# A decoder trunk on one core: squares carried from SBUF to SBUF in sixteen transfers, and a second input pair transposed at once

## The chip, the cores and the metric

The kernel runs on one core of a Trainium2 chip. The metric is the time of one execution on the device, in microseconds (us). Three executions of the kernel before took between 2108.84 and 2110.66 us, with a median of 2109.48 us. One more execution was profiled, and every row below comes from that one.

## The reference

The input is 256 tokens of 2048 features in float32. Two layers follow one another. Each is a token mixer (a gated recurrence in layer 0, block-sparse attention in layer 1) and then an MLP with squared ReLU; after each sub-layer comes a LayerNorm with a scaled residual. The part that the change touches is the MLP:

```
def _sqrelu_mlp(x, w1, w2):
    h = jax.nn.relu(x @ w1)
    return (h * h) @ w2
x = LayerNorm(alpha * x + _sqrelu_mlp(x, mlp_w1[layer], mlp_w2[layer]))
```

The weight w1 is 2048 x 8192 and w2 is 8192 x 2048. Everything is float32.

## The kernel before

**Tiling.** All weights are read once, in 743 blocks of 128 partitions x 1024 (256 rows of a weight by 512 columns, 512 KB). SP (SyncE) loads each block into one of four stages (`wst`). ACT writes its rounded high part into one of eight slots (`wh`, L738), DVE writes the low part (`wl`, L992), and PE multiplies both. Eight blocks make a turn of 512 output columns. The activations stand with features on the partitions, as a high and a low part, in `xin` (the input of a mixer or of w1) and in `hid` (the input of w2).

**The MLP.** The 8192 hidden features go in four slabs of 2048. For each slab there are four turns with w1 (t = 0 to 3), which leave the hidden values in PSUM with tokens on the partitions, and then four turns with w2, which read `hid`. So the 512 hidden columns of each w1 turn have to be squared and transposed. Features of turn 3 are the last quarter of `hid`, which w2's first turn reaches in its seventh block.

**The path of the squares before.** ACT takes the ReLU out of PSUM into `sqr` (L927). DVE multiplies it by PSUM (L1322) and raises `psum_free`. SP's `squares_out` waits for that, ahead of the third block of the turn after the next one in its own order, and sends four transfers (one for each 32 tokens of the 128 on the partitions) to a scratch tensor in DRAM, `by_quad` (L313). `squares_back`, ahead of the fourth block, waits until the four have landed and reads the scratch into `quad` in one transfer (L318). DVE transposes `quad` in blocks of 32 x 32 into `sq_t` (`turn_squares`, L1298). ACT writes the high part into `hid` (L915) and DVE the low part (L1304).

**The order on the engines.** Each engine works through its own list in order. A block's place in a turn is its offset; the splits of a turn run from offset START (9) to NEXT (17), of which LATE (14) to 16 come after the ReLU. On DVE the order at the end of a w1 turn is: the product of the squares, the low parts of offsets 14, 15 and 16, then (in slab 0 alone) the two operations of `prepare` (L1169, L1174), then the transposition, the low part of offset 17, and the low part of the squares. On ACT it is: the ReLU, the high parts of 14, 15, 16 and 17, then the high part of the squares. A high part can't be written until PE has finished the block that held its slot.

**The start.** SP loads the input in eight pairs of 128-feature chunks, mixed with the first weight blocks; ACT loads the first two weight blocks. PE first multiplies a tile of ones (`keep_warm`, L485), transposes pair 0 (`input_pair`, L470), multiplies ones again, and begins the first turn. Pair 1 is transposed inside that turn, after its first chunk (`opening`), and pair k from 2 on ahead of block k - 1.

Of the kernel before, what the change touches and what calls it, by code (L numbers as in the profile page):

```python
# [23 lines left out]
F32 = mybir.dt.float32  # L24
F32R = mybir.dt.float32r
ALU = mybir.AluOpType
# [60 lines left out]
def build_trunk(nc, x, ln_g, ln_b, mlp_w1, mlp_w2, rg_w_in, rg_conv_w, rg_conv_b, rg_gate_a_w,  # L87
                rg_gate_a_b, rg_gate_x_w, rg_gate_x_b, rg_lambda, rg_w_out, moba_w_qkv, moba_w_out,
                rope, out):
    with ExitStack() as ctx:  # L90
# [3 lines left out]
        def sem(name):  # L94
            return ctx.enter_context(nc.semaphore(name))
# [35 lines left out]
        sqr = f2[:, 0:1024].rearrange("p (a n) -> p a n", a=HALVES)  # L131
        quad = f2[:, 1024:2048].rearrange("p (b n) -> p b n", n=P)
# [48 lines left out]
        res_link = sem("res_link")  # L181
        prepped = sem("prepped")
        sq_relu = sem("sq_relu")
        sq_out = sem("sq_out")
        sq_back = sem("sq_back")
        sq_turned = sem("sq_turned")
        sq_hi = sem("sq_hi")
# [30 lines left out]
        out_done = sem("out_done")  # L218
        stored = sem("stored")

        by_quad = nc.dram_tensor("sq_by_quad", (P, HALVES * COLS), F32, kind="Internal").ap()

        def banks(half):
            return ps[:, 4 * half:4 * half + 4, :]
# [13 lines left out]
        def _(sp):  # L238
            def load_block(src, kb, b):

                slot = kb % STAGE
                if b is not None:
                    sp.wait_ge(wl_done, b - (STAGE - 1))
                sp.dma_start(wst[:, slot, :].rearrange("p (k n) -> p k n", k=KCH), src)\
                  .then_inc(stage_full[slot], 16)
# [59 lines left out]
            def load_mlp(layer, b0, sq0, free):  # L305
                w2 = mlp_w2[layer].rearrange("(s r) n -> s r n", r=D)
                to_quad = by_quad.rearrange("(q t) (a i n) -> i t a q n", q=GROUP, a=HALVES, n=P)

                def squares_out(s, t):

                    sp.wait_ge(psum_free, free + s * (2 * NG) + t + 1)
                    for i in range(GROUP):
                        sp.dma_start(to_quad[i], sqr[i * 32:(i + 1) * 32, :, :].rearrange("t a (q n) -> t a q n", n=P))\  # L313
                          .then_inc(sq_out, 16)

                def squares_back(s, t):
                    sp.wait_ge(sq_out, (sq0 + s * NG + t + 1) * (16 * GROUP))
                    sp.dma_start(quad, by_quad.rearrange("p (b n) -> p b n", n=P)).then_inc(sq_back, 16)  # L318

                def load_w2(s, t, b, also={}):  # L320
                    slab = sp.snap(s + 0)
                    col = sp.snap(t * COLS)
                    for kb in range(BLOCKS):
                        if kb in also:
                            also[kb]()
                        src = w2[bass.ds(slab, 1), kb // 2 * COLS:(kb // 2 + 1) * COLS, bass.ds(col, COLS)]
                        src = src.rearrange("s (p c) n -> p (s c) n", c=GROUP)
                        load_block(src[:, kb % 2 * KCH:(kb % 2 + 1) * KCH, :], kb, b + kb)

                with sp.Fori(0, SLABS) as s:  # L330
                    def squares(t):
                        return {2: lambda: squares_out(s, t), 3: lambda: squares_back(s, t)}
# [12 lines left out]
            load_mlp(0, B_MLP0, 0, T_MLP0)  # L345
# [7 lines left out]
            load_mlp(1, B_MLP1, SLABS * NG, T_MLP1)  # L353
# [32 lines left out]
        def _(pe):  # L386
            one_by_one = [(n, low) for n in range(GROUP) for low in range(2)]
            by_twos = [(n, low) for m in range(0, GROUP, 2) for low in range(2) for n in (m, m + 1)]

            def turn(src, half, b, ready, between={}, opening=None):  # L390

                dst = banks(half)
                for kb in range(BLOCKS):
                    if kb in between:
                        between[kb]()
                    pe.wait_ge(pair_ready, ready + (kb + 1))
                    if opening and kb == 0:
                        pe.wait_ge(first_lo, 1)  # L400
                    else:
                        pe.wait_ge(wl_done, b + kb + 1)
                    for c in range(kb * KCH, (kb + 1) * KCH):
                        if opening and c == 1:
                            opening()
# [75 lines left out]
            def keep_warm(times, warm_bank=3):  # L481


                for _ in range(times):
                    pe.matmul(ps[:, warm_bank, 0:P], ones[:, :], ones[:, :], start=True, stop=True)  # L485

            pe.wait_ge(consts, 4)
            keep_warm(3)
            input_pair(0)
            keep_warm(3)  # L490
            between = {k - 1: lambda k=k: input_pair(k) for k in range(2, BLOCKS)}
            turn(xin, 0, B_U, R_X, {**between, BLOCKS - 1: parameters}, opening=lambda: input_pair(1))
# [238 lines left out]
        def _(act):  # L731
# [8 lines left out]
            def splits(b, turn_no, lo=AHEAD, hi=AHEAD + BLOCKS):  # L740
                for off in range(lo, hi):
                    split_hi(b, turn_no, off)
# [169 lines left out]
            def mlp(b0, sq, n):  # L912
# [4 lines left out]
                def w1_turns(s):  # L917
                    for t in range(NG):
                        b, no = b0 + s * SLAB_BLOCKS + t * BLOCKS, b0 // BLOCKS + s * (2 * NG) + t
                        splits(b, no, START, START + 1)  # L920
                        if t:
                            squares_hi(s, t - 1)
                        splits(b, no, START + 1, LATE)
                        act.wait_ge(mm_done, b + BLOCKS)
                        if t:
                            act.wait_ge(sq_turned, sq + s * NG + t)
                        act.activation(sqr, banks(t % 2)[:, 0:HALVES, :], ACT.Relu).then_inc(sq_relu, 1)  # L927
                        splits(b, no, LATE, NEXT)

                def w2_turns(s, last):  # L930
                    for t in range(last):
# [17 lines left out]
                last_pair(out, out // BLOCKS, n)  # L949

            out_unit(B_RO, 0)
            mlp(B_MLP0, 0, 1)
            with act.Fori(0, NG // 2) as it:
                for j in range(2):
                    g = it * 2 + j
# [27 lines left out]
            mlp(B_MLP1, SLABS * NG, 3)  # L983


        @block.vector
        def _(dve):
# [306 lines left out]
            def mlp(b0, sq, free, n):  # L1294
                def turn_squares(s, t):

                    dve.wait_ge(sq_back, (sq + s * NG + t + 1) * 16)
                    dve.transpose(sq_t.rearrange("p c (b t) -> p b c t", t=32),  # L1298
                                  quad.rearrange("p b (r c) -> p b c r", c=GROUP)).then_inc(sq_turned, 1)

                def squares_lo(s, t):
                    rows = slice(t * GROUP, (t + 1) * GROUP)
# [10 lines left out]
                def w1_turns(s):  # L1313
                    for t in range(NG):
                        b = b0 + s * SLAB_BLOCKS + t * BLOCKS
                        if t:
                            with_squares(s, t - 1, b)
                        else:
                            splits(b, START, LATE)
                        dve.wait_ge(sq_relu, sq + s * NG + t + 1)  # L1320
# [136 lines left out]
```

## Time and profile before

| what | value |
|---|---|
| three executions, median (lowest to highest) | 2109.48 us (2108.84 to 2110.66) |
| the profiled execution, its own time | 2110.28 us |
| its span, from the first to the last instruction | 2108.5 us |
| PE busy | 2091.5 us |
| DVE, ACT busy | 1316.9, 975.1 us |
| mean granted TensorE clock | 0.999 of full speed |

The span is 1.78 us shorter than the time of the same execution. Lines of the program are written L422; PEld is PE's weight load, SPq and ACTq are the engines as they issue DMAs. A DMA's issue time is how long the issuing engine is held; its landing time counts from the issue to the arrival of the data.

### The profile page before, as it was taken

How to read it: one execution, taken by the hardware profiler on the slowest of the kernel's cores; microseconds unless marked ns; L12 is line 12 of the kernel's file. 1: busy time of each engine (PE TensorE's matmuls, PEld its weight loads, DVE VectorE, ACT ScalarE, POOL GpSimd, SP SyncE). 2: the span in 40 equal slices, each digit the busy share in tenths (PEclk: the TensorE clock that was granted, in tenths of full speed). 3: DMA queues.
4: the chain of work that ended last, by engine and by line, in shares of the span. 5: the costliest groups of instructions: out<-in, count | busy, mean ns of one | idle time of the engine just before them, and what ended most of it. 6: DMA issues, size and time to landing. Idle time of an engine off the chain costs nothing.

```text
span 2108.5 us, 28846 instructions
## 1 busy us (share of the span) xinstructions
PE 2091.5 (99%) x9914; PEld 1751.4 (83%) x9914; DVE 1316.9 (62%) x1246; ACT 975.1 (46%) x1140; POOL 21.3 (1%) x16
## 2 busy tenths in 40 slices
PE   9999999999999999999999999999999999999999
PEld 7898888888888888888988888888888888878887
DVE  5869666765655565565766666576755645555565
ACT  5596454443443443443644445354434434443442
POOL 0000010000000000000000000010000000000000
PEclk9999999999999999999999999999999999999999
DMA  7665757766766776675554556658766866766773
GB/s 243 190 204 187 238 180 250 248 201 197 242 219 184 242 229 195 204 253 166 190 187 161 164 169 228 201 191 255 233 199 203 256 198 190 250 198 225 241 229 100
DMA packets 249924, 439.68 MB, mean 209 GB/s; under 512 B 15056, under 2 KB 54224, under 8 KB 248816
## 3 DMA queue, kind: packets, MB, share of 16 engines
q1 hardware_dynamic: 248416, 432.79, 64.7%
q10 hardware_dynamic: 1424, 5.77, 0.7%
q8 instruction: 53, 0.87, 0.2%
q14 instruction: 31, 0.25, 0.0%
HBM read 419.63 MB, written 18.87 MB: 208 GB/s over the span
## 4 chain that ended last, share of the span: by engine, by line
PE 88%; DMA 4%; DVE 3%; issue 2%; ACT 2%; SPq 1%; ACTq 0%; DVEq 0%
PE ps L422 68%; PE ps L414 8%; PE ps L411 4%; DMA f<-sq_by_quad 2%; PE ps L707 1%; PE ps L706 1%; PE ps L705 1%; DMA sq_by_quad<-f 1%; DVE wl L992 1%; DVE gate L1066 1%; DMA wst<-in_rg_w_in_dram 1%; SPq L313 1%; ACT wh L738 1%; PE ps L552 1%; DVE f L1322 0%
## 5 line engine op out<-in xcount | busy, mean ns | idle before, releaser
L992 DVE TENSOR_TENSOR wl<-wst,wh 128x1024 fp32r<-128x1024 f32 x743 | 890.7, 1220 | 336.7 <-ACT wh L738 332.1
L738 ACT ACTIVATE wh<-wst 128x1024 fp32r<-128x1024 f32 x743 | 772.0, 1058 | 656.5 <-PE ps L422 416.1
L422 PE MATMUL ps<-wh,hid 128*128 128x512 f32 x2560 | 697.9, 390 | 5.9 <-DVE hid L1304 5.9
L422 PEld LDWEIGHTS ps<-wh,hid 128*128 128x128 f32 x2560 | 479.7, 188 | 107.9 <-issue 6.6
L422 PE MATMUL ps<-wh,xin 128*128 128x512 f32 x2048 | 548.9, 389 | 0.0
L422 PEld LDWEIGHTS ps<-wh,xin 128*128 128x128 f32 x2048 | 384.0, 188 | 79.3
L422 PE MATMUL ps<-wl,hid 128*128 128x512 f32 x1280 | 405.2, 390 | 0.0
L414 PE MATMUL ps<-xin,wh 128*128 128x512 f32 x960 | 332.4, 397 | 1.9 <-DVE wl L992 1.1
L422 PE MATMUL ps<-wl,xin 128*128 128x512 f32 x1024 | 315.2, 389 | 0.0
L422 PEld LDWEIGHTS ps<-wl,hid 128*128 128x128 f32 x1280 | 240.6, 188 | 50.2
L411 PE MATMUL ps<-xin,wl 128*128 128x256 f32 x960 | 257.3, 278 | 0.0
L422 PEld LDWEIGHTS ps<-wl,xin 128*128 128x128 f32 x1024 | 192.2, 188 | 40.0
L414 PEld LDWEIGHTS ps<-xin,wh 128*128 128x128 f32 x960 | 176.5, 189 | 39.1 <-issue 1.5
L411 PEld LDWEIGHTS ps<-xin,wl 128*128 128x128 f32 x960 | 181.0, 189 | 5.5
L1298 DVE STREAM_TRANSPOSE f<-f 128x1024 f32<-128x1024 f32 x32 | 63.9, 1997 | 189.3 <-DMA f<-sq_by_quad 189.3
L915 ACT ACTIVATE hid<-f 128x1024 fp32r<-128x1024 f32 x32 | 34.0, 1063 | 243.8 <-DVE f L1298 243.8
L1182 DVE TENSOR_TENSOR f<-f,ps 128x1024 f32<-128x1024 f32 x36 | 44.0, 1221 | 95.2 <-PE ps L422 95.2
L1322 DVE TENSOR_TENSOR f<-f,ps 128x1024 f32<-128x1024 f32 x32 | 39.1, 1221 | 43.3 <-ACT f L927 43.0
L927 ACT ACTIVATE f<-ps 128x1024 f32<-128x1024 f32 x32 | 32.8, 1026 | 48.9 <-PE ps L422 48.9
L705 PE MATMUL ps<-wh,xin 128*128 128x512 f32 x128 | 50.6, 395 | 0.0
L707 PE MATMUL ps<-wl,xin 128*128 128x512 f32 x128 | 49.8, 389 | 0.0
L706 PE MATMUL ps<-wh,xin 128*128 128x512 f32 x128 | 49.8, 389 | 0.0
(138 smaller groups left out, 835.9 us busy)
## 6 DMA issues: line engine op xcount, KB each, us to landing
wst<-in_mlp_w_dram SPq DMA_DIRECT2D x512, 512.0 KB, 4.1
wst<-in_moba_w_qkv_dram SPq DMA_DIRECT2D x96, 512.0 KB, 4.6
wst<-in_rg_w_in_dram SPq DMA_DIRECT2D x62, 512.0 KB, 4.3
wst<-in_rg_w_out_dram SPq DMA_DIRECT2D x32, 512.0 KB, 4.7
sq_by_quad<-f SPq DMA_DIRECT2D x128, 128.0 KB, 2.9
f<-sq_by_quad SPq DMA_DIRECT2D x32, 512.0 KB, 5.1
wst<-in_moba_w_out_dram SPq DMA_DIRECT2D x32, 512.0 KB, 4.5
f<-in_x_dram SPq DMA_DIRECT2D x8, 256.0 KB, 6.3
```

The source lines that it names most:

```text
L411: mm = pe.matmul(dst[:, n, 0:T], wl[:, s, w], src[:, c, 0, :], start=False, stop=(c == NC - 1))
L414: pe.matmul(dst[:, n, :], wh[:, s, w], src[:, c, :, :], start=(c == 0), stop=False)
L422: return pe.matmul(banks(half)[:, a, :], src[:, c, part, a * P:(a + 1) * P], (wl if low else wh)[:, s, w], start=(c == 0 and part + low == 0),
L705: pe.matmul(X[:, a, :], xin[:, c, 0, tok], wh[:, s, w], start=(c == 0), stop=False)
L706: pe.matmul(X[:, a, :], xin[:, c, 1, tok], wh[:, s, w], start=False, stop=False)
L707: mm = pe.matmul(X[:, a, :], xin[:, c, 0, tok], wl[:, s, w], start=False, stop=(c == NC - 1))
L738: act.activation(wh[:, off % SPLITS, :], wst[:, slot, :], ACT.Copy).then_inc(wh_done, 1)
L915: act.activation(hid[:, t * GROUP:(t + 1) * GROUP, 0, :], sq_t, ACT.Copy).then_inc(sq_hi, 1)
L992: dve.tensor_tensor(wl[:, off % SPLITS, :], wst[:, off % STAGE, :], wh[:, off % SPLITS, :], ALU.subtract).then_inc(wl_done, 1)
L1182: dve.tensor_tensor(res[:, :, cols], res[:, :, cols], banks(half)[:, 0:HALVES, :], ALU.add)\
L1298: dve.transpose(sq_t.rearrange("p c (b t) -> p b c t", t=32), quad.rearrange("p b (r c) -> p b c r", c=GROUP)).then_inc(sq_turned, 1)
L1322: dve.tensor_tensor(sqr, sqr, banks(t % 2)[:, 0:HALVES, :], ALU.mult).then_inc(psum_free, 1)
```

## The change

The path of the squares loses the scratch in DRAM. ACT writes the ReLU in two operations (one for each 128 tokens) into a `sqr` whose columns are reordered, so that each 32 x 256 piece is contiguous on its partition. DVE squares `sqr` by itself and no longer reads PSUM. Sixteen transfers of 32 partitions x 1 KB take the pieces from `sqr` to `quad`, eight issued by SP at the place of `squares_out`, and eight by ACT after the high part of offset 14, behind a new wait of ACT for `psum_free`. `squares_back` and its wait on SP go. The transposition of DVE waits for all sixteen and reads `quad` along contiguous columns. Since the hidden features now stand in `hid` in their natural order, w2's rows are loaded in that order too. At the start, `keep_warm` multiplies five times instead of three ahead of pair 0, and pair 1 is transposed before the first turn instead of inside it.

```diff
-                def squares_back(s, t):
-                    sp.wait_ge(sq_out, (sq0 + s * NG + t + 1) * (16 * GROUP))
-                    sp.dma_start(quad, by_quad.rearrange("p (b n) -> p b n", n=P)).then_inc(sq_back, 16)
+                    for i in range(2):
+                        for q in range(GROUP):
+                            sp.dma_start(quad[q * 32:(q + 1) * 32, i, :], sqr[i * 32:(i + 1) * 32, q, :])\
+                              .then_inc(sq_back, 16)
...
-                        src = w2[bass.ds(slab, 1), kb // 2 * COLS:(kb // 2 + 1) * COLS, bass.ds(col, COLS)]
-                        src = src.rearrange("s (p c) n -> p (s c) n", c=GROUP)
+                        src = w2[bass.ds(slab, 1), kb * KCH * P:(kb + 1) * KCH * P, bass.ds(col, COLS)]
+                        load_block(src.rearrange("s (k p) n -> p (s k) n", p=P), kb, b + kb)
...
-            keep_warm(3)
+            keep_warm(5)
             input_pair(0)
             keep_warm(3)
+            input_pair(1)
...
-                        act.activation(sqr, banks(t % 2)[:, 0:HALVES, :], ACT.Relu).then_inc(sq_relu, 1)
-                        splits(b, no, LATE, NEXT)
+                        for a in range(HALVES):
+                            by_part = sqr.rearrange("p q (c a r) -> p a c q r", c=GROUP, a=HALVES)[:, a]
+                            by_col = banks(t % 2)[:, a, :].rearrange("p (c q r) -> p c q r", c=GROUP, q=GROUP)
+                            act.activation(by_part, by_col, ACT.Relu).then_inc(sq_relu, 1)
+                        splits(b, no, LATE, LATE + 1)
+                        act.wait_ge(psum_free, free + s * (2 * NG) + t + 1)
+                        for i in range(2, GROUP):
+                            for q in range(GROUP):
+                                act.dma_start(quad[q * 32:(q + 1) * 32, i, :], sqr[i * 32:(i + 1) * 32, q, :])\
+                                   .then_inc(sq_back, 16)
+                        splits(b, no, LATE + 1, NEXT)
...
-                    dve.wait_ge(sq_back, (sq + s * NG + t + 1) * 16)
-                    dve.transpose(sq_t.rearrange("p c (b t) -> p b c t", t=32),
-                                  quad.rearrange("p b (r c) -> p b c r", c=GROUP)).then_inc(sq_turned, 1)
+                    dve.wait_ge(sq_back, (sq + s * NG + t + 1) * (16 * GROUP * GROUP))
+                    dve.transpose(sq_t.rearrange("p c (a i t) -> p i (c a) t", a=HALVES, t=32),
+                                  quad.rearrange("p i (b r) -> p i b r", r=32)).then_inc(sq_turned, 1)
...
-                        dve.tensor_tensor(sqr, sqr, banks(t % 2)[:, 0:HALVES, :], ALU.mult).then_inc(psum_free, 1)
+                        dve.tensor_tensor(sqr, sqr, sqr, ALU.mult).then_inc(psum_free, 1)
```

## Rows read from the trace of the kernel before

**Rows 1.** The page, busy time of each engine (share of the span) and instructions.

```profile
PE 2091.5 (99%) x9914; PEld 1751.4 (83%) x9914; DVE 1316.9 (62%) x1246; ACT 975.1 (46%) x1140; POOL 21.3 (1%) x16
```

**Rows 2.** The waits of PE: us in total, times, longest.

```profile
PE ps L422 <- DVE hid L1304: 5.9, 7, 2.1
...
PE ps L470 <- DMA f<-in_x_dram: 1.1, 1, 1.1
```

**Rows 3.** The chain in one slab's passage to w2: start us, us, what.

```profile
920.06 1.04 ACT f L927
921.12 1.23 DVE f L1322
...
924.31 2.78 DMA sq_by_quad<-f
...
927.11 5.13 DMA f<-sq_by_quad
...
932.27 0.04 DVE f L1298
...
935.46 1.24 DVE hid L1304
```

**Rows 4.** PE's timeline, two of seven restarts: slab 0, and the passage of Rows 3.

```profile
412.68 1.19 PE L422 MATMUL ps<-wh,hid 128*128 128x512 f32 x4 [1.24 <-DVE hid L1304]
```

```profile
936.74 1.20 PE L422 MATMUL ps<-wh,hid 128*128 128x512 f32 x4 [0.40 <-DVE hid L1304]
```

**Rows 5.** DVE's timeline, passage of slab 0: the first of `prepare`'s two operations.

```profile
404.35 1.22 DVE L1169 SCALAR_TENSOR_TENSOR f<-f,gate 128x1024 f32<-128x1024 f32 x1
```

**Rows 6.** ACT's timeline behind the ReLU of Rows 3: two high parts.

```profile
920.98 2.00 ACT L738 ACTIVATE wh<-wst 128x1024 fp32r<-128x1024 f32 x2
```

**Rows 7.** Issues of DMAs by line: ns lowest/median/highest, first and last start; L313's landing.

```profile
L313 SPq DMA_DIRECT2D sq_by_quad<-f x128: 585/611/1783, 333.3 to 2014.3; - x128
...
DMA to landing us min/median/max: 2.4/2.9/5.2
```

```profile
L897 ACTq DMA_DIRECT2D out_dram<-f x2: 350/352/353, 2102.8 to 2104.9; - x2
```

```profile
L273 SPq DMA_DIRECT2D ropet<-in_rope_dram x1: 1357/1357/1357, 25.4 to 25.4; - x1
```

**Rows 8.** Groups of instructions by shape: busy us, mean ns of one, idle before.

```profile
L1298 DVE STREAM_TRANSPOSE f<-f 128x1024 f32<-128x1024 f32 x32 | 63.9, 1997 | 189.3 <-DMA f<-sq_by_quad 189.3
```

```profile
L895 ACT ACTIVATE f<-ps 128x512 f32<-128x512 f32 x2 | 1.2, 598 | 1.5 <-PE ps L623 1.5
```

**Rows 9.** The start: PE's timeline, then stretches with PE's busy time (matmuls), PEclk, DMA.

```profile
7.96 1.19 PE L414 MATMUL ps<-xin,wh 128*128 128x512 f32 x2 [0.82 <-DVE wl L1014]
...
10.66 1.05 PE L470 MATMUL ps<-ident,f 128*128 128x128 f32 x4
11.37 0.89 PE L414 MATMUL ps<-xin,wh 128*128 128x512 f32 x2
...
13.03 0.60 PE L470 MATMUL ps<-ident,f 128*128 128x128 f32 x4
14.70 0.47 PE L414 MATMUL ps<-xin,wh 128*128 128x512 f32 x1 [1.07 <-DVE wl L992]
```

```profile
8.00:10.70 2.70, 2.70 (x9) 1.00 1.07 385
...
14.70:17.60 2.90, 2.90 (x16) 1.00 0.62 192
```

**Rows 10.** Landings: the input's second pair, issued at 1.3 us; ACT's block 1.

```profile
L261 SPq DMA_DIRECT2D f<-in_x_dram x1: 478/478/478, 1.3 to 1.3; - x1
DMA to landing us min/median/max: 5.9/5.9/5.9
```

```profile
L752 ACTq DMA_DIRECT2D wst<-in_rg_w_in_dram x1: 457/457/457, 1.7 to 1.7; - x1
...
DMA to landing us min/median/max: 7.4/7.4/7.4
```

More of the change, by code:

```diff
@@ L130, in build_trunk @@
         rot = f3[:, 3072:4096].rearrange("p (c t) -> p c t", t=T)
-        sqr = f2[:, 0:1024].rearrange("p (a n) -> p a n", a=HALVES)
-        quad = f2[:, 1024:2048].rearrange("p (b n) -> p b n", n=P)
+        sqr = f2[:, 0:1024].rearrange("p (q n) -> p q n", q=GROUP)
+        quad = f2[:, 1024:2048].rearrange("p (i n) -> p i n", i=GROUP)
         sq_t = f2[:, 2048:3072].rearrange("p (c t) -> p c t", t=T)
@@ L183, in build_trunk @@
         sq_relu = sem("sq_relu")
-        sq_out = sem("sq_out")
         sq_back = sem("sq_back")
@@ L219, in build_trunk @@
         stored = sem("stored")
-        by_quad = nc.dram_tensor("sq_by_quad", (P, HALVES * COLS), F32, kind="Internal").ap()
         def banks(half):
@@ L303, in load_rows, with load_mlp @@
                       .then_inc(rows_loaded, 16)
-            def load_mlp(layer, b0, sq0, free):
+            def load_mlp(layer, b0, free):
                 w2 = mlp_w2[layer].rearrange("(s r) n -> s r n", r=D)
-                to_quad = by_quad.rearrange("(q t) (a i n) -> i t a q n", q=GROUP, a=HALVES, n=P)
                 def squares_out(s, t):
                     sp.wait_ge(psum_free, free + s * (2 * NG) + t + 1)
-                    for i in range(GROUP):
-                        sp.dma_start(to_quad[i], sqr[i * 32:(i + 1) * 32, :, :].rearrange("t a (q n) -> t a q n", n=P))\
-                          .then_inc(sq_out, 16)
-                def squares_back(s, t):
-                    sp.wait_ge(sq_out, (sq0 + s * NG + t + 1) * (16 * GROUP))
-                    sp.dma_start(quad, by_quad.rearrange("p (b n) -> p b n", n=P)).then_inc(sq_back, 16)
+                    for i in range(2):
+                        for q in range(GROUP):
+                            sp.dma_start(quad[q * 32:(q + 1) * 32, i, :], sqr[i * 32:(i + 1) * 32, q, :])\
+                              .then_inc(sq_back, 16)
                 def load_w2(s, t, b, also={}):
@@ L325, in load_w2 @@
                             also[kb]()
-                        src = w2[bass.ds(slab, 1), kb // 2 * COLS:(kb // 2 + 1) * COLS, bass.ds(col, COLS)]
-                        src = src.rearrange("s (p c) n -> p (s c) n", c=GROUP)
-                        load_block(src[:, kb % 2 * KCH:(kb % 2 + 1) * KCH, :], kb, b + kb)
+                        src = w2[bass.ds(slab, 1), kb * KCH * P:(kb + 1) * KCH * P, bass.ds(col, COLS)]
+                        load_block(src.rearrange("s (k p) n -> p (s k) n", p=P), kb, b + kb)
                 with sp.Fori(0, SLABS) as s:
                     def squares(t):
-                        return {2: lambda: squares_out(s, t), 3: lambda: squares_back(s, t)}
+                        return {2: lambda: squares_out(s, t)}
                     with sp.Fori(0, 2) as t:
@@ L344, in _ @@
             load_rows(0)
-            load_mlp(0, B_MLP0, 0, T_MLP0)
+            load_mlp(0, B_MLP0, T_MLP0)
             with sp.Fori(0, NG) as g:
@@ L352, in _ @@
                 load_turn(moba_w_out[0], t * COLS, B_MO + t * BLOCKS)
-            load_mlp(1, B_MLP1, SLABS * NG, T_MLP1)
+            load_mlp(1, B_MLP1, T_MLP1)
             for h in range(HALVES):
@@ L388, in _, with turn @@
             by_twos = [(n, low) for m in range(0, GROUP, 2) for low in range(2) for n in (m, m + 1)]
-            def turn(src, half, b, ready, between={}, opening=None):
+            def turn(src, half, b, ready, between={}, halved=False):
                 dst = banks(half)
@@ L398, in turn @@
                     pe.wait_ge(pair_ready, ready + (kb + 1))
-                    if opening and kb == 0:
+                    if halved and kb == 0:
                         pe.wait_ge(first_lo, 1)
@@ L403, in turn @@
                     for c in range(kb * KCH, (kb + 1) * KCH):
-                        if opening and c == 1:
-                            opening()
+                        if halved and c == 1:
                             pe.wait_ge(wl_done, 1)
@@ L487, in _ @@
             pe.wait_ge(consts, 4)
-            keep_warm(3)
+            keep_warm(5)
             input_pair(0)
             keep_warm(3)
+            input_pair(1)
             between = {k - 1: lambda k=k: input_pair(k) for k in range(2, BLOCKS)}
-            turn(xin, 0, B_U, R_X, {**between, BLOCKS - 1: parameters}, opening=lambda: input_pair(1))
+            turn(xin, 0, B_U, R_X, {**between, BLOCKS - 1: parameters}, halved=True)
             pe.wait_ge(prm_ready, 1)
@@ L910, in out_unit, with mlp @@
                 last_pair(b0 + 2 * BLOCKS, b0 // BLOCKS + 2, n)
-            def mlp(b0, sq, n):
+            def mlp(b0, sq, free, n):
                 def squares_hi(s, t):
@@ L951, in _ @@
             out_unit(B_RO, 0)
-            mlp(B_MLP0, 0, 1)
+            mlp(B_MLP0, 0, T_MLP0, 1)
             with act.Fori(0, NG // 2) as it:
@@ L982, in _ @@
             out_unit(B_MO, 2)
-            mlp(B_MLP1, SLABS * NG, 3)
+            mlp(B_MLP1, SLABS * NG, T_MLP1, 3)
         @block.vector
@@ L1319, in w1_turns @@
                             splits(b, START, LATE)
-                        dve.wait_ge(sq_relu, sq + s * NG + t + 1)
-                        dve.tensor_tensor(sqr, sqr, banks(t % 2)[:, 0:HALVES, :], ALU.mult).then_inc(psum_free, 1)
+                        dve.wait_ge(sq_relu, (sq + s * NG + t + 1) * HALVES)
+                        dve.tensor_tensor(sqr, sqr, sqr, ALU.mult).then_inc(psum_free, 1)
                         splits(b, LATE, NEXT)
```

## The prediction

> **What bounds the kernel now.** I read the page's busy times first, then PE's waits, then the chain through one passage from w1 to w2, then the timelines of the start. The reader is to see that PE is the bound: it is busy for 2091.5 of 2108.5 us [rows 1], so that no edit here can win more than PE's waits. The matmuls themselves don't change. Of the waits in the change's reach one recurs, for the low part of the squares, L1304: 5.9 us in 7 waits [rows 2]. There are eight passages (four slabs, two layers). One of the seven waits stands in slab 0 (1.24 us [rows 4]); the other six, in slabs 1 to 3, share 4.7 us. The rest is at the start: 1.1 us for the input's first pair [rows 2], 0.82 and 1.07 us around the first turn [rows 9].
>
> **The deadline at a passage.** I count from the start of the ReLU, which follows w1's last matmul. PE can work through w2's first six blocks before it needs the squares; in the passage shown it runs dry at 936.74 - 0.40 = 936.34 us [rows 4], and the ReLU began at 920.06 us [rows 3]. So the low part has 16.3 us. It came at 935.46 + 1.24 = 936.70, or 16.6 us. In that chain the ReLU takes 1.06, the product 1.25, three issues 1.96 (0.65 us each), the last transfer out 2.8 and the one back 5.15 us, and the stretch from the transposition's start to the low part's end 936.70 - 932.27 = 4.4 us [rows 3].
>
> **The new path, in order.** Call e the spacing of issues on one queue.
> - ReLU in two halves of 0.6 us each [rows 8]: 1.2. The product of the same size as before: 1.25. So the issues begin at 2.45.
> - ACT has done the high part of offset 14 by about then (it started right behind the ReLU, two of them took 2.0 us [rows 6]); it now waits for the product and issues eight transfers until 2.45 + 8e. SP issues its eight in the same time.
> - Queued behind them on ACT are the high parts of offsets 15 and 16 (2.0 us [rows 6]), and DVE's low part of 16, 1.25 with the handover (its size is that of the product), stands ahead of the transposition. DVE is therefore free at 5.7 + 8e. The blocks for PE themselves are in no danger: offset 15 is multiplied seven blocks later, and six blocks take the 16.3 us above.
> - The last transfer is issued at 2.45 + 7e. Transfers by L313 landed 2.4 to 5.2 us after their issue, 2.9 in the median [rows 7], also when the next one was issued 0.65 us behind. With that median they have landed at 5.35 + 7e, ahead of DVE; a landing has to take over 3.3 us + e before it counts.
> - The stretch of 4.4 us follows. The low part ends at 10.1 + 8e, and in slab 0 by `prepare`'s two operations later, 2 x 1.23 [rows 5], at 12.6 + 8e.
>
> **The price of an issue.** The trace shows no transfer of this shape. Bounds: 0.35 us for a plain transfer from ACT's queue over 128 partitions, 1.36 us for the only one of 32 rows into 32 partitions (`ropet`) [rows 7]. Between them stands L313, which reads the same 32 partitions of `sqr`: 0.61 us [rows 7]. It has eight pieces for each partition where the new ones have one, so I take a little less, 0.56, and e = 0.60 with the gap. Then the low part ends at 14.9 us in slabs 1 to 3: no wait, with 1.4 us to spare, and the 4.7 us are won. In slab 0 it ends at 17.4: 1.1 us of wait in each layer, 2.2 instead of 1.24, a loss of 1.0. At e = 0.39 the waits of slab 0 go too (12.6 + 3.1 = 15.7); at 0.65 they are 1.5 each.
>
> **The transposition.** It takes 1997 ns [rows 8], where the product of the same 1024 columns takes 1.23 us [rows 3]. It reads every fourth column now and contiguous ones after. Bounds are 1.2 and 2.0 us; I take 1.6, which makes slab 0's waits 0.7 each, 1.4 in sum. The Trainium skill (SBUF — State Buffer, Door 1: The DMA port swizzle) says that accesses that stay in one 16-byte line run at full bandwidth and each that crosses into a new line pays. Every fourth float32 is a new line each time. By that page the transposition falls to about 1.2 us, an estimate, and slab 0's waits to 0.3 each; by the row as it stands they stay at 1.1. The gain at the passages, by my terms, is 5.9 - 1.4 = 4.5 us, with 2.9 (e = 0.65, 2.0 us) and 5.9 as its ends.
>
> **Costed at nothing.** In the other 24 turns the same path runs, but `hid` isn't read before the slab's w2: PE has no wait there and gets none while ACT keeps up. ACT's list for a turn is eight high parts, the ReLU, the squares' high part and eight issues, about 8.5 + 1.2 + 1.1 + 4.8 = 15.6 us of eight blocks' 21.8 (16.3 / 6 x 8); this cover is gone from e = 1.4 on. SP's loads behind the issues (offset 18) start about 2.5 us later than behind four issues, for a block that PE reaches ten blocks after the ReLU. `squares_back` and its wait on SP held loads and go. w2's rows come in other order but with the same piece size: 0.
>
> **The start.** Two more multiplications of ones, of two matmuls each, at the start's pace of about 0.3 us [rows 9], fill the 1.1 us in which PE waits for the input [rows 2]: 0, at most 0.1. Pair 1 lands at 1.3 + 5.9 = 7.2 us [rows 10], when the second set of ones is about done; transposing it takes up to 1.05 us [rows 9], so that the first turn starts at 8.1 to 8.3 instead of 7.96. It saves 11.37 - 10.66 = 0.7 us inside the turn. The first block then ends at 8.2 + (13.03 - 7.96 - 0.7) = 12.6, pair 2 takes to 13.1, and block 1 starts there instead of at 14.70. It is ready for that: block 1 lands at 1.7 + 7.4 = 9.1 [rows 10], and its high and low part (1.0 and 1.25) are done at 11.4. Gain 1.6 us. The other end: PE's pace was 0.30 us a matmul from 8.0 to 10.7 us and 0.18 after 14.7 [rows 9]. That is the pace of the lower of the two clocks, 1.2 GHz, though the granted clock of both stretches reads 1.00; ahead of it PE had been idle twice. If PE without these gaps is fast from 8 us on, block 1 starts at 11.5, when it is ready: gain 3.2 us. I take 2.0, nearer to the row.
>
> **Sum.** 4.5 + 2.0 = 6.5 us off the profiled execution's 2110.28 gives 2103.8; the median of the runs lies 0.8 lower, so 2103.0 for the runs. The forecast's own range is 2100.4 (5.9 + 3.2) (off the runs' 2109.5) to 2105.0 (2.9 + 1.6).
>
> **The rivals.**
> - ACT's issues become the wait (slower). The price at which it decides: six passages wait by 8e - 6.2, two by 8e - 3.7; with the 7.5 us won (5.9 + 1.6) this is even at e = 0.81. With 1.36 us an issue, e = 1.40: 6 x 5.0 + 2 x 7.5 = 45 us of waits, 2110 + 45 - 7.5 = 2148 us. For it speaks `ropet`'s row; against it the 128 issues of L313, with a median of 0.61. Chance 0.09.
> - The transfers land as late as the scratch did (no change). Behind weight loads on the same queue L313 took up to 5.2 us; sixteen small ones together may take that or more. At landings near 5 us, the slabs 1 to 3 still just escape, above it the old waits return and only the start's 1.6 remains: 2107.9. Chance 0.16.
> - The start's gain is eaten before it arrives (by late loads in the first 100 us): 2109.5 - 4.5 = 2105.0 with the passages as forecast, 2106.6 with their low end. Chance 0.09, half of it within 0.2%.
> - A small transfer pays its fixed time alone, one after another: eight landings of 2.4 us put the transposition at 21.7, the low part at 26, ten us late at eight passages, 2180 us. The Trainium skill (DMA: Bandwidth & Descriptors, Rules for kernel authors) speaks for large transfers, since small ones pay mostly overhead. By that rule this rival follows only if the overheads don't overlap; the trace has four of L313 0.65 us apart, each landing 2.4 us or more after its own issue, which is overlap. Chance 0.01.
>
> **Chances.** 0.2%, or 4.2 us, is about what a measurement of this kernel can tell from no change; faster means under 2105.3. The forecast has 0.65; with half of the third rival, 0.69 faster; 0.21 the same; 0.10 slower. The range 2100.2 to 2110.5 takes in the forecast and the cases of no gain, and leaves out the slow ones and half of the extremes.
>
> **What would show it.** Right: no wait of PE for L1304 in slabs 1 to 3 and under 1.5 us in each slab 0; issues of 0.4 to 0.65 us on both queues; the transposition waiting for ACT's work rather than for a DMA; block 1 starting near 13 us. Wrong: a PE wait for L1304 longer than 2 us, issues of more than 0.8 us, or landings above 5 us. The transposition's mean tells which of 1.2 and 2.0 holds.

## The result, and the profile after

The kernel after takes 2099.49 us in the median of five executions (2099.15 to 2101.41), the one before 2109.48 us in the five timed beside it (2105.60 to 2116.34). The ratio is 0.9948, 95% interval 0.9934 to 0.9963: 10.0 us faster. The forecast was 2103.0 us with a range from 2100.2, so the sign held, and the time came 0.7 us below the range. Six executions on another occasion (e10 below) gave 2100.63 us against 2109.41, ratio 0.9958 [0.9945, 0.9971]; that median lies inside the range, 0.4 us from its lower end.

The profiled execution of after took 2101.41 us, the longest of its five, with a span of 2099.6; that of before 2110.28, with a span of 2108.5. The two traces differ by 8.9 us, and these are what rows can account for.

PE's waits after (what for: us in total, times, longest), against [rows 2], and then the two restarts from PE's timeline, against [rows 4]:

```profile
PE ps L414 <- DVE hid L1306: 2.3, 2, 1.2
```

```profile
410.55 1.19 PE L414 MATMUL ps<-wh,hid 128*128 128x512 f32 x4 [1.04 <-DVE hid L1306]
...
1496.54 1.19 PE L414 MATMUL ps<-wh,hid 128*128 128x512 f32 x4 [1.25 <-DVE hid L1306]
```

Seven waits for the low part of the squares have become two: one in slab 0 of each layer, none in slabs 1 to 3. The chain that ended last through the passage of slab 0 in layer 0 (start us, us, what), against [rows 3], shows the new path:

```profile
393.72 0.60 ACT f L923
...
394.34 1.24 DVE f L1324
...
395.60 0.52 ACTq L928
...
400.28 0.61 ACTq L928
...
400.99 1.07 ACT wh L731
...
403.23 1.22 DVE wl L994
404.45 1.14 DVE f L1171
...
406.76 1.24 DVE f L1300
...
409.19 1.24 DVE hid L1306
```

ReLU, product, eight issues from ACT, the high and low part queued behind them, `prepare`, the transposition, the low part of the squares. No transfer stands in it: the transposition follows DVE's own work. In slab 1, without `prepare`, ACT's and DVE's timelines read:

```profile
568.65 1.09 ACT L923 ACTIVATE f<-ps 128x512 f32<-128x512 f32 x2 [3.09 <-PE ps L414]
...
571.03 5.30 ACTq L928 DMA_DIRECT2D f<-f  x8
```

```profile
579.80 1.24 DVE L1300 STREAM_TRANSPOSE f<-f 128x1024 f32<-128x1024 f32 x1
...
582.23 1.23 DVE L1306 TENSOR_TENSOR hid<-f,hid 128x1024 fp32r<-128x1024 f32 x1
```

The low part ends 582.23 + 1.23 - 568.65 = 14.8 us after the ReLU's start, ahead of the deadline of 16.3. The prices behind it, against [rows 7] and [rows 8]: issues by line (ns lowest, median, highest; then landing in us), and the transposition's group (busy us, mean ns, idle before):

```profile
L311 SPq DMA_DIRECT2D f<-f x256: 512/592/1708, 331.9 to 2010.4; - x128
...
DMA to landing us min/median/max: 1.8/1.8/4.2
```

```profile
L928 ACTq DMA_DIRECT2D f<-f x256: 514/613/1642, 331.9 to 2010.7; - x128
...
DMA to landing us min/median/max: 1.8/1.9/4.4
```

```profile
L1300 DVE STREAM_TRANSPOSE f<-f 128x1024 f32<-128x1024 f32 x32 | 39.6, 1237 | 0.0
```

The start, PE's timeline, against [rows 9]:

```profile
7.44 0.66 PE L462 MATMUL ps<-ident,f 128*128 128x128 f32 x4 [0.55 <-DMA f<-in_x_dram]
7.85 0.71 PE L406 MATMUL ps<-xin,wh 128*128 128x512 f32 x2
...
10.73 0.60 PE L462 MATMUL ps<-ident,f 128*128 128x128 f32 x4
12.61 0.47 PE L406 MATMUL ps<-xin,wh 128*128 128x512 f32 x1 [1.28 <-DVE wl L994]
```

The first block takes 2.9 us, where it and pair 1 took 5.1 before (7.96 to 13.03); then PE waits 1.28 us for block 1, whose transfer landed 8.4 us after its issue (7.4 before [rows 10]).

**Where the 8.9 us are.** ACT's ReLU begins when PE has ended a turn with w1, so its start is a clock for PE's progress. From the ReLU of the last w1 turn of a slab to the first of the next slab PE does the same work each time: four turns with w2, one with w1. In ACT's timelines of before, then of after, around slab 2 of layer 1:

```profile
1832.02 1.03 ACT L927 ACTIVATE f<-ps 128x1024 f32<-128x1024 f32 x1 [0.59 <-PE ps L422]
1944.79 1.03 ACT L927 ACTIVATE f<-ps 128x1024 f32<-128x1024 f32 x1 [4.32 <-PE ps L422]
```

```profile
1828.70 1.09 ACT L923 ACTIVATE f<-ps 128x512 f32<-128x512 f32 x2 [2.84 <-PE ps L414]
1937.50 1.09 ACT L923 ACTIVATE f<-ps 128x512 f32<-128x512 f32 x2 [4.32 <-PE ps L414]
```

That is 112.77 us before and 108.80 after. All six such stretches, with the wait of PE inside each:

| layer, slab | before, us | wait in it | after, us | wait in it |
|---|---|---|---|---|
| 0, 0 | 110.33 | 1.24 | 110.15 | 1.04 |
| 0, 1 | 109.32 | 0.23 | 108.80 | none |
| 0, 2 | 109.41 | 0.30 | 108.80 | none |
| 1, 0 | 109.11 | none shown | 110.33 | 1.25 |
| 1, 1 | 109.38 | 0.30 | 108.80 | none |
| 1, 2 | 112.77 | 2.08 | 108.80 | none |

Without a wait a stretch takes 108.80 us. With one it takes the wait and 0.28 to 0.31 us more: a restart has its own price. (The profile models the ends of PE's matmuls, so a wait as it shows it need not begin where the loss begins; the 0.3 us are what the time between two ReLUs grows by beyond that wait.) Slab 0 of layer 1 paid it before with no wait long enough to show (109.11). And the stretch with 2.08 us is longer by another 112.77 - 108.80 - 2.08 - 0.29 = 1.60 us. The stretches behind that restart (columns: us, busy time and instructions of PE, PEld, DVE, ACT, POOL, then PEclk, DMA share, GB/s) say why:

```profile
1852.00:1854.00 2.00, 2.00 (x6) 1.52 (x6) 1.82 (x3) 1.06 (x1) 0.00 (x0) 0.50 0.61 170
1854.00:1856.00 2.00, 2.00 (x9) 1.59 (x8) 1.06 (x1) 0.70 (x1) 0.00 (x0) 0.76 0.98 357
1856.00:1858.00 2.00, 2.00 (x10) 1.65 (x9) 0.25 (x1) 0.61 (x2) 0.00 (x0) 1.00 0.88 284
```

After the wait the granted clock fell to 0.50, the level of 1.2 GHz, and 2 us held 6 matmuls instead of 10. So the eight passages of before cost 5.9 us of waits, 8 x 0.3 of restarts and 1.6 of clock, 9.9 us; those of after 2.3 + 2 x 0.3 = 2.9. The difference of 7.0 and the start's 1.9 (the ReLU ahead of the first passage begins at 393.22 instead of 395.16) are the 8.9 us. The last slab of each layer has no next slab and isn't in the table; from its ReLU on, to the next layer's passage and to the end, the two traces differ by 0.7 and 1.6 us, which are its waits of before, 0.40 and 1.33 us, and a restart each.

### The profile page after: what moved, and what is told of

Read it like the earlier page. It is cut to its first block, busy times and chain, and to the rows that moved or that the text cites. A ratio compares the mean times of both kernels' runs of the same rounds, so it can differ in the third digit from the quotient of the medians.

```text
span 2099.6 us, 29218 instructions
## 1 busy us (share of the span) xinstructions
PE 2086.8 (99%) x9918; PEld 1749.7 (83%) x9918; DVE 1291.7 (62%) x1246; ACT 977.5 (47%) x1172; POOL 21.3 (1%) x16
## 4 chain that ended last, share of the span: by engine, by line
PE 97%; DVE 1%; ACT 1%; ACTq 1%; issue 1%; DMA 0%; DVEq 0%
PE ps L414 73%; PE ps L406 11%; PE ps L403 5%; PE ps L700 1%; PE ps L699 1%; PE ps L698 1%; PE ps L545 1%; ACTq L928 0%; DMA wst<-in_rg_w_in_dram 0%; PE ps L713 0%; PE ps L583 0%; PE ps L688 0%; PE ps L510 0%; PE ps L512 0%; PE ps L586 0%
## 5 line engine op out<-in xcount | busy, mean ns | idle before, releaser
L1184 DVE TENSOR_TENSOR f<-f,ps 128x1024 f32<-128x1024 f32 x36 | 44.0, 1221 | 94.1 <-PE ps L414 94.1
L1324 DVE TENSOR_TENSOR f<-f 128x1024 f32<-128x1024 f32 x32 | 39.2, 1225 | 85.7 <-ACT f L923 85.6
L923 ACT ACTIVATE f<-ps 128x512 f32<-128x512 f32 x64 | 34.7, 595 | 90.2 <-PE ps L414 90.2
L1306 DVE TENSOR_TENSOR hid<-f,hid 128x1024 fp32r<-128x1024 f32 x32 | 39.2, 1225 | 3.0
```

Of the source, the lines that this page charges most:

```text
L923: act.activation(by_part, by_col, ACT.Relu).then_inc(sq_relu, 1)
L1184: dve.tensor_tensor(res[:, :, cols], res[:, :, cols], banks(half)[:, 0:HALVES, :], ALU.add)\
L1306: dve.tensor_tensor(hid[:, rows, 1, :], sq_t, hid[:, rows, 0, :], ALU.subtract)\
L1324: dve.tensor_tensor(sqr, sqr, sqr, ALU.mult).then_inc(psum_free, 1)
```

## The experiments

**e1 and e2: the two halves of the change, each alone.** e1 is the kernel before with the start of after, e2 the kernel after with the start of before.

```
-            keep_warm(3)
+            keep_warm(5)
             input_pair(0)
             keep_warm(3)
+            input_pair(1)
...
-            turn(xin, 0, B_U, R_X, {...}, opening=lambda: input_pair(1))
+            turn(xin, 0, B_U, R_X, {...}, halved=True)
```

> The kernel before with the edits of the start alone (five and three multiplications of ones, pair 1 transposed ahead of the first turn). The changed kernel won 10.0 us where 6.5 were forecast; its trace has block 1 start at 12.6 instead of 14.7 us. Theory A (the surplus comes from the passages, where each wait of PE costs more than its own length): block 1 starts at 12.6 again, the gain stays at 2.1 us through the whole run, 2107.4 us, and PE's waits for L1304 stay at 5 to 6 us in sum. Rival B (the start gives more than its profile shows, since other executions start faster): 2104 us or less.

> The changed kernel with the start of before. Theory A: PE's waits for the squares fall from 5.9 to 2.3 us (slab 0 of each layer alone), and with them go five refills of about 0.25 us and the stretch at the lower clock behind the longest wait (1.6 us): a gain of 6.5 to 8, 2101.5 to 2103 us, though the waits themselves explain only 3.6. Rival B: only the 3.6 of the waits, 2105.9 us. Rival C (less traffic on the DMA queues speeds everything): the spacing of matmuls in undisturbed stretches of the MLP falls below that of before, and the gain is spread evenly over the slabs instead of sitting at the passages.

e1: 2107.06 us (2103.53 to 2112.90, 12 executions) against 2109.55, ratio 0.9991 [0.9979, 1.0004]. This interval takes in no change at all: in the times, the start's gain isn't clear of the spread that the old path brings. The trace shows it: block 1 starts at 11.68 us instead of 14.70, where Theory A had 12.6, and the ReLU ahead of the first passage begins at 392.15 instead of 395.16, 3.0 us earlier. PE's waits for the squares have nearly the sum of before:

```profile
11.68 0.48 PE L413 MATMUL ps<-xin,wh 128*128 128x512 f32 x1 [0.28 <-DVE wl L992]
```

```profile
PE ps L421 <- DVE hid L1304: 5.2, 7, 2.0
```

One by one they differ: in the passage of [rows 3] PE waits 0.40 us in before and 2.00 in e1.

e2: 2104.5 us (2103.79 to 2105.22, 12), ratio 0.9973 [0.9964, 0.9982], with the two waits of after, 2.3 us. By the medians the start alone is worth 2.5 us, which is not clear of noise, and the squares alone 5.0: 7.5 of the 10.0, and the rest is not assigned. The 5.0 lie between Theory A (6.5 to 8) and Rival B (3.6), so both missed. Rival C falls: in before, after and e2 alike a turn of w1 between two ReLUs takes 21.76 us, and the gain sits at the passages. e2's spread is 1.4 us where that of before is 11 (2106.44 to 2117.41) and e1's 9.4: with the old path the waits change from execution to execution. In e2's trace all its stretches from ReLU to ReLU are those of after to 0.01 us, but the stretch with the attention of layer 1, code that no edit touches, takes 1.2 us longer than in after's first trace; e10 and e11 take that up. The profiled executions of before and e2 differ by 5.6 us (2110.28 against 2104.70), and without these 1.2 us by 6.8, about the 7.0 of the passages.

**e3: `prepare` behind the squares.** In slab 0 the next layer's token groups are prepared after the low part of the squares instead of ahead of the transposition.

```
-                    prepare(n - 1, t)
-                    w2_turn(0, t, b)
+                    if t:
+                        prepare(n - 1, t)
+                    w2_turn(0, t, b, lambda: prepare(n - 1, 0))
```

> The changed kernel with the first pair of operations of prepare in slab 0 moved behind the low part of the squares on DVE. My step says that they alone make slab 0 late (2.45 us ahead of the transposition, for waits of 1.04 and 1.25 us): the two waits vanish, 2.3 us and two refills, 2096.5 to 2097.2 us. Rival: the place of the wait only moves (the addition into the residual is late, or a weight's low part), 2099.5 us as before the edit.

2097.7 us (2097.47 to 2098.89), ratio 0.9943 [0.9928, 0.9958], 0.5 us above the forecast's 2097.2; its trace has the longer attention of layer 1 too. PE's waits have no row for the squares left, and every stretch of the table is 108.80 us. So it is `prepare` that made slab 0 miss the deadline, and each of the two waits was worth its length and a restart: 110.15 and 110.33 fall to 108.80, 2.9 us in sum.

**e4: all sixteen issues from SP.** ACT issues none, SP all.

```
-                    for i in range(2):
+                    for i in range(GROUP):
...
-                        act.wait_ge(psum_free, free + s * (2 * NG) + t + 1)
-                        for i in range(2, GROUP): ... act.dma_start(quad[...], sqr[...])
```

> The changed kernel with all sixteen transfers issued by SP, none by ACT. If the spacing of issues is what sets the path (0.65 us each, landing 1.8 us after the issue), the last is issued at 2.45 + 15 x 0.65 = 12.2 us after the ReLU began and lands at 14.0, the low part ends at 17.7, and PE waits about 1.4 us at all eight passages: 11 us instead of 2.3, 2108 to 2111 us, back at the time of before. Rival (ACT's share is not needed, the transfers pile up on the same DMA engines anyway): 2099 to 2101 us.

2140.42 us (2135.53 to 2144.48), ratio 1.0152 [1.0130, 1.0173]: the sign of the theory, at several times its size. From the waits of PE, SP's timeline, and ACT's waits:

```profile
PE ps L414 <- DVE hid L1300: 26.4, 8, 6.6
```

```profile
393.36 5.77 SPq L242 DMA_DIRECT2D wst<-in_mlp_w_dram  x4
399.76 10.06 SPq L311 DMA_DIRECT2D f<-f  x16
410.08 1.62 SPq L242 DMA_DIRECT2D wst<-in_mlp_w_dram  x3
```

```profile
ACT wh L731 <- DMA wst<-in_mlp_w_dram: 186.3, 252, 3.9
```

In after, SP's loads behind its eight issues in the same passage:

```profile
400.83 11.25 SPq L242 DMA_DIRECT2D wst<-in_mlp_w_dram  x5
```

Sixteen issues take 10.06 us one after another, each transfer still landing about 1.9 us after its own issue (the median). What the expectation left out stands behind them on SP: the loads of weights, which go on at 410.08 us, where after has them at 400.83. ACT then waits 186.3 us for these blocks (97.1 in after), its own list reaches the ReLU late (397.24 us in this passage, with no idle time of ACT ahead of it; 393.22 in after, behind a wait for PE), and the chain begins with that delay. The waits of PE, 1.61 to 6.56 us, also bring five falls of the granted clock, which the last section lists. The issue's time is thus not only a step of the path but a stop for all that is queued behind it.

**e5: the transposition with a stride.** The transposition reads with a step again, and writes as in after. The step is not the old one, though the expectation takes it for that: a piece of `quad` has 256 columns here, so `(r b)` with r = 32 reads every eighth column, a step of 32 bytes, where before read every fourth, a step of 16. This part of the computation is changed, since the squares' columns come out in another order.

```
-                                  quad.rearrange("p i (b r) -> p i b r", r=32))
+                                  quad.rearrange("p i (r b) -> p i b r", r=32))
```

> The kernel after, whose one transposition of the squares reads its source with a step of 16 bytes, as the one of the kernel before does, instead of in lines of 128 bytes; the columns of the squares come out in another order, so this part of the computation is changed. Theory (the step makes the difference of 1997 ns to 1237 ns): the transposition takes 1.95 to 2.05 us, TensorE waits 0.76 us longer at slab 0 of each layer (1.8 and 2.0 us instead of 1.04 and 1.25), slabs 1 to 3 keep a slack of 0.7 us and do not wait; 2099.49 + 1.5 to 1.9 = 2101 to 2101.5 us, or up to 3 us more if the clock falls behind a wait of 2 us. Rival (the old transposition was longer because of the layout of what it wrote, or because of the scratch): 1.24 us again and 2099.5 us.

2105.06 us (2101.85 to 2106.62, 10), ratio 0.9983 [0.9974, 0.9993]. The group, and two restarts on PE's timeline:

```profile
L1300 DVE STREAM_TRANSPOSE f<-f 128x1024 f32<-128x1024 f32 x32 | 68.0, 2124 | 0.3 <-DMA f<-f 0.3
```

```profile
411.23 1.19 PE L414 MATMUL ps<-wh,hid 128*128 128x512 f32 x4 [1.94 <-DVE hid L1306]
...
1498.07 1.18 PE L414 MATMUL ps<-wh,hid 128*128 128x512 f32 x4 [2.15 <-DVE hid L1306]
```

The stride alone makes 1237 ns into 2124, and the waits grow by these 0.9 us. That a step of 16 bytes costs the 1997 ns of before is not shown by itself, since before also wrote in another order; but the rival, for which the stride costs nothing, falls. The median grew by 5.6 us, more than the 1.5 to 1.9 expected and the 3 more for a fall of the clock; the profiled execution by 4.0 (2105.37 against 2101.41). Behind 411.23 the granted clock stayed at 1.00; behind 1498.07 it fell to 0.50, and that stretch takes 112.88 us: 108.80 + 2.15 + 0.29, and 1.64 for the clock. There is also a new wait of 0.51 us at 2022.75, in the last passage, where ACT's eight issues took 6.34 us instead of 5.3 (6.17 in the same place in after, which has no wait there). Two times 0.9, 1.64 and this wait with its restart make 4.2, about the profiled difference; the rest of the median's growth stays open.

**e6 and e7: waits of a chosen length.** Two, then four transpositions of the same size into spare columns, ahead of the last one of slabs 1 to 3.

```
                 def turn_squares(s, t, more=0):
...
+                    for k in range(more):
+                        spare = f3[:, k * 1024:(k + 1) * 1024]...
+                        dve.transpose(spare..., quad.rearrange("p i (b r) -> p i b r", r=32))
```

> The kernel after with two more transpositions of the same size, into columns that are spare, ahead of the one of the squares in slabs 1 to 3 of each layer (six passages): 2.4 us of work of VectorE against a slack of 1.46 us. Theory (a wait of TensorE costs its length and about 0.25 us of refill, and one of under 1.6 us leaves the granted clock at 1.00): six waits of 0.8 to 1.0 us, and 6 x (0.9 + 0.25) = 7 us; 2106 to 2107 us. Rival 1 (a wait costs its length alone): 5.4 us, 2104.9 us. Rival 2 (each wait drops the clock, 1.6 us each): 2116 us.

> The same with four more transpositions: 4.7 us of work of VectorE against the slack of 1.46 us. Theory (a wait of over 2 us costs its length, the refill, and 1.6 us where the granted clock falls to 0.50 behind it): six waits of 3.2 us, 6 x (3.2 + 0.25) = 20.7 us, and up to 6 x 1.6 = 9.6 us for the clock; 2124 to 2130 us, with rows of a granted clock of 0.50 behind most of the six. Rival (length alone): 19.2 us, 2118.7 us, and a granted clock of 1.00 throughout.

e6: 2107.89 us (2107.41 to 2110.16), 8.4 above after's first median and 7.3 above e10's, where 7 was forecast; e7: 2132.06 us (2128.29 to 2135.04), 32.6 and 31.4 above, and 2 above the end of its forecast. Restarts of slab 1 in layer 0, in e6 and then in e7, where slab 3 is shown too:

```profile
584.65 1.19 PE L414 MATMUL ps<-wh,hid 128*128 128x512 f32 x4 [0.91 <-DVE hid L1310]
```

```profile
586.68 1.18 PE L414 MATMUL ps<-wh,hid 128*128 128x512 f32 x4 [3.16 <-DVE hid L1310]
...
944.71 1.21 PE L414 MATMUL ps<-wh,hid 128*128 128x512 f32 x4 [3.08 <-DVE hid L1310]
```

e6's four stretches with a wait of 0.91 or 0.92 take 109.99 to 110.01 us: 108.80, the wait, and 0.28 to 0.30. That is the restart by itself, and "length alone" falls. e7's waits of 3.16 us make stretches of 113.89, 113.66, 113.87 and 112.24 us, which is 1.64, 1.41, 1.62 and 0 beyond wait and restart. The stretches of e7 behind 586.68 and behind 944.71 show both cases in the clock (third column from the end):

```profile
586.68:588.68 2.00, 2.00 (x8) 1.60 (x9) 2.00 (x2) 1.39 (x2) 0.00 (x0) 0.84 0.71 244
588.68:590.68 2.00, 2.00 (x6) 1.62 (x5) 1.60 (x3) 1.06 (x1) 0.00 (x0) 0.50 0.82 215
...
944.71:946.71 2.00, 2.00 (x9) 1.63 (x10) 2.00 (x2) 1.47 (x2) 0.00 (x0) 1.00 0.78 243
946.71:948.71 2.00, 2.00 (x10) 1.67 (x9) 1.69 (x3) 1.06 (x1) 0.00 (x0) 1.00 0.67 199
```

In the profiled execution four of six waits ended in a lower clock. That execution is the shortest of its four; the median above it fits more of them, but no rows of the others show that.

**e8 and e9: block 1 earlier.** SP waits for the second input pair before its first load of weights, so that block 1 on ACT's queue meets less traffic; e9 adds this to e3.

```
+                if kb == 2:
+                    sp.wait_ge(x_loaded[1], 16)
```

> The kernel after with SP waiting for the second input pair ahead of its own first load of a block of weights, so that block 1, which ScalarE's queue loads, shares the transfer engines with less. Theory (what is left of the start's gain hangs on when block 1 lands): its load lands in 4 to 6 us instead of 8.4, the first group of block 1 starts at 11.0 to 11.7 us instead of 12.61, and the time is 2098.5 to 2099.2 us, with less spread from run to run. Rival (the blocks behind it, held back, come later than TensorE wants them): TensorE waits at block 2 or 3 instead, and the time is 2099.5 us or up to 2 us more.

> The kernel after with both edits: the next layer's token groups prepared behind the last squares of slab 0 instead of ahead of them, and SP's first weight load held until the second input pair has landed. Theory (the two act at places that don't meet, and the second bought nothing in the median): no wait of TensorE for the squares, block 1 starts at 11 to 11.5 us, 2097.2 to 2097.8 us. Rival (the held load pays once the slab-0 waits are gone): 2096.5 us or less.

Block 1 landed 7.0 us after its issue instead of 8.4, and PE's timeline in e8 has no wait there:

```profile
10.80 0.60 PE L464 MATMUL ps<-ident,f 128*128 128x128 f32 x4
11.20 0.47 PE L408 MATMUL ps<-xin,wh 128*128 128x512 f32 x1
```

In the profile that is worth 1.1 us (span 2098.5 against 2099.6), but the medians don't move: e8 2099.47 us (2099.14 to 2100.26) against after's 2099.49, where 2098.5 to 2099.2 was expected, and e9 2097.55 us (2097.02 to 2097.78) against e3's 2097.7. So e8's theory missed; e9's, which had the second edit at nothing, came out. The executions of after that were not profiled took 1.3 to 2.3 us less than the profiled one; that they had block 1 in time already is a likely reason, but it is argued and not shown.

**e10 and e11: the same kernels once more.** after and e2, not edited.

> The kernel after, not edited, for a second profiled execution beside the first. Theory (how long block 1 waits is a matter of the single execution, in which its load lands between 7.5 and 10.2 us): block 1 starts at 11.2 to 12.6 us, the two waits for the squares are again 1.04 and 1.25 us to 0.05 us, a group of pairs of the attention in the second layer takes 73.25 us, and the granted clock is 1.00 behind every wait; median 2099.3 to 2099.8 us. Rival (the first profile caught the usual course): block 1 at 12.6 us again.

> The kernel with the change of the squares alone, not edited, for a second profiled execution. Theory (the groups of pairs of the second layer that took 73.64 us instead of 73.25 in the first profile fell into a slower pace of TensorE by the chance of their start, as two of three groups do in one execution of the kernel with four more transpositions): the groups take 73.25 us, or some of them do, and the time is 1 to 1.6 us below 2104.5 us. Rival (the kernel's order of instructions sets the pace): 73.64 us in every group again, and 2104.5 us.

e10: block 1 starts at 12.38 us, the waits are 1.06 and 1.26. The groups of the attention took 73.64 us, where the first trace of the same kernel has 73.25; between the ReLUs on either side that is 1.2 us, about the difference of the two medians; that the executions without a profile had the same pace is not shown. e11: 2104.47 us, 73.64 again. So both expectations failed on the pace. The kernel's order of instructions doesn't set it: one kernel shows both paces in two executions, and e7 both within one (73.27 for the first group, 73.64 for the next two). Nor does the chip: e1 to e8 ran on one and e9 to e11 on another, and each shows both (e2 and e8, e10 and e9). Chance at the start of an execution is neither shown nor excluded. The matmuls of the attention's projections show the two paces, over the same group in after and in e10 (busy us, mean ns):

```profile
L406 PE MATMUL ps<-xin,wh 128*128 128x512 f32 x128 | 44.0, 394 | 0.0
L403 PE MATMUL ps<-xin,wl 128*128 128x256 f32 x128 | 34.2, 277 | 0.0
```

```profile
L406 PE MATMUL ps<-xin,wh 128*128 128x512 f32 x128 | 44.4, 397 | 0.0
L403 PE MATMUL ps<-xin,wl 128*128 128x256 f32 x128 | 34.4, 279 | 0.0
```

Both at a granted clock of 1.00. What sets this pace stays open. With it the sums close: e3, whose trace has the longer pace, lies 2.9 us below e10, as the two slab-0 passages say.

## Where the prediction was right, and which step of it failed

- **The path.** Right in order, place and end: no wait in slabs 1 to 3, one in each slab 0, the transposition behind ACT's work and not behind a transfer. An issue cost 5.29 / 8 = 0.66 us on ACT and 0.62 on SP, against 0.60. The low part ended 14.8 us after the ReLU (forecast 14.9 less the 0.4 of a shorter transposition), in slab 0 17.2 and 17.4 (forecast 17.0).
- **The transposition.** 1237 ns against the 1.6 taken. The Trainium skill (SBUF — State Buffer, Door 1: The DMA port swizzle), whose 16-byte lines gave an estimate of 1.2, agrees with the row. e5 shows that a stride makes it longer, 2124 ns at a step of eight floats; for the old step of four there is only the 1997 ns of before. That saved 0.4 us more in each slab 0 than was taken, and the dearer issues took it back (8 x 0.06 us): waits of 1.04 and 1.25 us, 2.3 in sum, where 1.4 was forecast. This term was 0.9 too good.
- **The step that failed** is the premise that "no edit here can win more than PE's waits", and the sum that follows from it at the passages, "5.9 - 1.4 = 4.5 us": it priced a wait of PE by its length alone. Measured, the passages gave 7.0 us while the waits for the squares fell by only 3.6 (5.9 - 2.3). PE's busy time, which the premise took as fixed, fell itself, from 2091.5 to 2086.8 us over the whole span. At the passages the other 3.4 are time in which PE counts as busy: six restarts fewer at 0.3 us (1.8; before paid for one without a wait to show), and 1.6 for the lower clock behind one wait of 2.08 us. e6 shows the restart by itself, e5 and e7 the price of the clock. The rows for it were there before: [rows 2] gave the 2.1 as the longest wait, and the clock behind it could have been read.
- **The start.** 2.0 forecast; 1.9 between the two traces and 3.0 in e1's trace (2.5 in e1's median, not clear of noise). It came by the other way than the one preferred: the first turn began at 7.85 us instead of 8.1 to 8.3, PE ran block 0 in 2.9 us, or 0.18 us a matmul, as the end of 3.2 us said, with one wait of 0.55 us ahead of it in place of two of 1.06 and 0.82, and then waited 1.28 us for block 1. The time of the transfer, not PE's pace, set it: the load landed at 10.1 us, and its high and low part take 2.2 more. The prediction read the old pace of 0.30 us as that of the lower clock; the granted clock of those rows reads 1.00, so the runs don't show what made it slow.
- **The whole.** For the profiled execution the sum gave 2103.8 and 2101.41 came: 3.4 us more from restarts and clock, 0.9 less from slab 0, 0.1 less from the start. The median of after lies 1.9 below its profiled execution, while the forecast took over the 0.8 of before; that is the other 1.1 of the 3.5, and why those executions were faster is not shown.
- **The rivals.** Late transfers: landings of 1.8 to 1.9 us in the median and none in the chain. ACT's issues as the wait: even at e = 0.81 by the prediction, and 0.66 came; e4 shows what lies past that point, by way of SP. Transfers paying their time one after another: they landed 1.8 to 1.9 us after their own issues in the median, at a spacing of 0.6 us, so their times overlap. The start eaten: the trace of after still has its 1.9 us at the first passage, that of e1 3.0.

## What to carry to other kernels

A wait of the engine that bounds a kernel costs more than its length: add the restart (0.3 us here), and look at the granted clock behind each of the longer waits before you price them. When work moves to an engine's DMA queue, price the issues as time that the queue is closed to everything behind them, and split them over two queues where each has slack. When a deadline is missed by a little, look for work ahead of it in the same list that nobody needs yet: moving `prepare` took 2.9 us out of the trace for a few lines.

## What the hardware showed that was not expected

- Whether the granted clock falls behind a wait of PE for the squares isn't told by its length alone. It fell to 0.50 at waits of 1.94, 2.54, 3.04, 4.64 and 6.56 us (e4), 2.08 (before), 2.15 (e5), and three of five of 3.08 to 3.16 and 3.80 (e7). It stayed at 1.00 behind 1.94 (e5), 2.00 (e1), 2.51 and 3.59 (e4), the other two of e7, and every wait of 1.61 us and less. So 1.94 us did both. A fall cost 1.4 to 1.64 us where a stretch of the table's kind holds it. One of e4's, behind the wait of 1.94 us:

```profile
593.32 1.85 PE L414 MATMUL ps<-wh,hid 128*128 128x512 f32 x4 [1.94 <-DVE hid L1300]
```

```profile
594.00:595.00 1.00, 1.00 (x4) 0.71 (x4) 0.96 (x1) 0.92 (x1) 0.00 (x0) 0.50 1.05 404
```

- A transposition of 128 x 1024 float32 on VectorE took 1237 ns with contiguous reads (after), 2124 with a step of eight floats (e5), and 1997 with a step of four and another order of writes (before).
- Sixteen transfers of 32 KB between partitions of SBUF, eight on each of two queues, take 5.3 us of issues (6.17 in the last passage), and each lands 1.8 to 1.9 us after its own issue in the median, 4.4 at most (after); a single queue takes 10.06 us for the issues (e4).
- Untouched matmuls kept one of two paces, 0.5% apart, at the same granted clock, and changed between them within one execution (e7).
